# A second buffer for the gMLP's normalized rows, and a semaphore for each modulation store

### Which function is being tuned?

```python
for i in range(2):                          # layer 0: attention, layer 1: gMLP
    sh_m, sc_m, gt_m, sh_f, sc_f, gt_f = split(silu(c) @ ada_w[i] + ada_b[i], 6)
    h = x * (1 + sc_m) + sh_m
    y = attention(h) if i == 0 else chunked_spatial_gating(h)
    x = layer_norm(ALPHA * x + (1 + gt_m) * y, post_ln_g[i, 0], post_ln_b[i, 0])
    h = x * (1 + sc_f) + sh_f
    y = hierarchical_moe(h)                 # 32 experts, 2 per token
    x = layer_norm(ALPHA * x + (1 + gt_f) * y, post_ln_g[i, 1], post_ln_b[i, 1])

def chunked_spatial_gating(h):              # chunks of 128 rows
    u, v = split(gelu(h @ w_in + b_in)); v = layer_norm(v)
    return (u * (tril(w_s) @ v + b_s)) @ w_out + b_out
```

### What was edited?

The store of a modulation row has three semaphores in turn. The normalized rows of even gMLP tiles still go to `xnb[1]`, those of odd tiles to the second half of the tile `gtbm`, read as bf16. ScalarE waits for the transposes and the store of the tile two back. Before the first odd tile it waits until VectorE has folded the gate rows, which lie in `gtbm`, into the output weights.

```diff
+        xn1 = [xnb[1], gtb16[:, 1024:2048]]
...
-        st_mod = dsig("st_mod")
+        st_mod = dsig("st_mod", 3)
...
-                    turned(1, t - 2, xnb[1], 4)
+                    turned(1, t - 2, xn1[t % 2], 4)
...
-                    if t - 1 >= 1:
-                        act.wait_ge(*pe_fin.at(1, t - 2, 1))
-                        act.wait_ge(*st_xh.at(1, t - 2))
-                    xhat(1, t - 1, x_of(1, t - 1), xnb[1], 1)
+                    if t - 1 >= 2:
+                        act.wait_ge(*pe_fin.at(1, t - 3, 1))
+                        act.wait_ge(*st_xh.at(1, t - 3))
+                    if t == 1:
+                        act.wait_ge(*dve_v.at("fold", 3))
+                    xhat(1, t - 1, x_of(1, t - 1), xn1[(t - 1) % 2], 1)
...
-                    store_xh(1, t - 1, xnb[1])
+                    store_xh(1, t - 1, xn1[(t - 1) % 2])
```

### What did one profiled run look like?

One profiled execution on the slowest core, in us unless ns is written; L12 is line 12 of the kernel. 1 busy time (PEld: TensorE's weight loads), 2 busy tenths in 40 slices (PEclk: granted clock), 3 DMA queues, 4 the chain that ended last, 5 costly groups with the idle time before them and its releaser, 6 DMA issues.

```text
span 2104.2 us, 31267 instructions; the slowest of 8 cores (2049.5 to 2104.2 us)
## 1 busy us (share of the span) xinstructions
PE 1304.6 (62%) x9655; PEld 801.4 (38%) x9655; DVE 1221.4 (58%) x2519; ACT 645.5 (31%) x1255; POOL 541.2 (26%) x642
## 2 busy tenths in 40 slices
PE   1578767686117766556058988877976076777700
PEld 1244444454105544344024443433433055555500
DVE  3345665665516665464157757657664555767578
ACT  1335444443102221111023443424432032222233
POOL 2131002020314444333001111201202154444344
PEclk9878888898658888778569999989988588889955
DMA  9979987879967999989954888766767639889885
GB/s 149 184 140 143 99 120 101 111 100 92 127 75 194 248 243 260 203 207 232 195 137 70 171 158 138 122 135 150 128 129 112 206 109 284 265 252 253 255 306 197
DMA packets 92555, 357.76 MB, mean 170 GB/s; under 512 B 33700, under 2 KB 33700, under 8 KB 80693
## 3 DMA queue, kind: packets, MB, share of 16 engines
q0 software_dynamic: 50800, 194.72, 57.1%
q1 hardware_dynamic: 41578, 160.85, 25.2%
HBM read 449.25 MB, written 160.58 MB: 290 GB/s over the span
## 4 chain that ended last, share of the span: by engine, by line
DMA 27%; PE 26%; DVE 25%; issue 14%; ACT 4%; another core or an unknown queue 2%; POOL 1%; SPq 1%; DVEq 1%; POOLq 0%; ACTq 0%
PE bank L878 7%; DMA sb_W<-moe_w 7%; DMA sb_W<-ys 6%; PE bank L892 3%; DMA sb_A<-adaP 3%; DMA xh<-sb_xnb 2%; PE bank L730 2%; DMA ys<-sb_hT,sb_slots 2%; DMA xd<-sb_hT 2%; PE bank L634 2%; DVE sb_hT L1618 2%; DVE sb_hT L1598 2%; PE bank L981 2%; DVE sb_x L1386 2%
## 5 line engine op out<-in xcount | busy, mean ns | idle before, releaser
L878 PE MATMUL bank<-sb_hT,sb_W 128*128 128x256 bf16 x1984 | 294.2, 312 | 54.3 <-DMA sb_W<-moe_w 54.3
L878 PEld LDWEIGHTS bank<-sb_hT,sb_W 128*128 128x128 bf16 x1984 | 215.2, 111 | 102.9 <-issue 56.4
L1165 ACT ACTIVATE sb_hT<-bank,sb_H 128x256 bf16<-128x256 f32 x256 | 130.4, 562 | 348.7 <-PE bank L860 347.8
L1598 DVE TENSOR_SCALAR sb_hT<-bank,sb_H 128x256 bf16<-128x256 f32 x256 | 127.3, 539 | 136.7 <-PE bank L860 122.3
L1800 POOL TENSOR_TENSOR sb_rstdt<-sb_mvt,sb_eps_t 128x1 f32<-128x1 f32 x48 | 8.9, 185 | 583.4 <-DVE sb_mvt L1376 583.3
L981 PE MATMUL bank<-sb_W,sb_Z 128*128 128x512 bf16 x512 | 141.3, 426 | 13.1 <-ACT sb_Z L1202 13.1
L1095 ACT ACTIVATE sb_xnb<-sb_hT,sb_nmr,sb_rstdt 128x1024 bf16<-128x1024 f32 x32 | 39.7, 1240 | 336.5 <-DVE sb_nmr L1380 302.4
L860 PE MATMUL bank<-sb_ident,sb_hT 128*128 128x128 bf16 x512 | 49.0, 240 | 144.8 <-DMA sb_hT<-xh,sb_slots 83.6
L933 PE MATMUL bank<-sb_x,sb_Z 128*128 128x512 bf16 x512 | 131.1, 402 | 6.3 <-DVE sb_cact_rep L1701 3.4
L892 PE MATMUL bank<-sb_W,sb_R 128*128 128x512 bf16 x496 | 130.3, 407 | 0.7 <-DVE sb_hT L1618 0.3
L1930 POOL DMA_INDIRECT ys<-sb_hT,sb_slots x88 | 97.4, 1107 | 106.9 <-DVE sb_hT L1618 92.3
(11 more groups left out here) (271 smaller groups left out, 2787.7 us busy)
## 6 DMA issues: line engine op xcount, KB each, us to landing
wb<-moe_w POOLq DMA_DIRECT2D x38, 1536.0 KB, 18.8
sb_W<-wb SPq DMA_DIRECT2D x36, 1536.0 KB
sb_W<-moe_w POOLq DMA_DIRECT2D x26, 1536.0 KB, 55.6
sb_W<-ys SPq DMA_DIRECT2D x64, 512.0 KB, 8.3
sb_A<-adaP POOLq DMA_DIRECT2D x30, 512.0 KB, 9.6
sb_x<-xin SPq DMA_DIRECT2D x16, 512.0 KB, 10.1
xd<-sb_x SPq DMA_DIRECT2D x16, 512.0 KB
sb_x<-gmlp_w_inP POOLq DMA_DIRECT2D x8, 1024.0 KB, 24.8
```

The costliest lines, as they stand in the source:

```text
L878: ins = pe.matmul(banks[b][:, f * 256:(f + 1) * 256], wgu[:, k, fc:fc + 128], hTe[i][:, k, :], start=(k == 0), stop=(k == 7))
L1165: ins = act.activation(out=hTe[e % 2][:, k, :], in_=banks[0][:, k2 * 256:(k2 + 1) * 256], func=AF.Identity, scale=H1[haff][:, k:k + 1], bi ...
L1598: ins = dve.tensor_scalar(out=hTe[e % 2][:, k, :], in0=banks[1][:, k2 * 256:(k2 + 1) * 256], scalar1=H1[haff_i][:, k:k + 1], scalar2=H0[ha ...
```

### How fast was the old version?

| | before |
|---|---|
| time, median of 3 | 2065.41 us (2060.43 to 2099.05) |
| span of the profiled execution, slowest core (core 7) | 2104.2 us |
| spans of the 8 cores in it | 2049.5 to 2104.2 us |
| mean granted TensorE clock, die 0 / die 1 | 0.737 / 0.817 |
| TensorE busy | 1304.6 us (62%) |
| VectorE busy | 1221.4 us (58%) |
| ScalarE busy | 645.5 us (31%) |
| GpSimd busy | 541.2 us (26%) |
| HBM read, written | 449.25 MB, 160.58 MB |

### What was predicted before the run?

The prediction took a store's landing at the gMLP's end, not an engine, as the bound. The slowest core should gain 8 to 23 us, taken as 11: 2065 - 11 = 2054 us, 2034 to 2068 in 8 of 10 cases.

### Faster or slower?

The edit saved 0.83% of the run time.

| | before | after |
|---|---|---|
| time, median of 6 | 2069.53 us (2060.43 to 2099.05) | 2051.44 us (2048.84 to 2055.43) |
| after / before | | 0.9917, 95% interval 0.9889 to 0.9944 |
| span of the profiled execution | 2104.2 us (core 7) | 2053.9 us (core 3) |
| spans of the 8 cores in it | 2049.5 to 2104.2 us | 2004.5 to 2053.9 us |
| TensorE / VectorE busy | 1304.6 / 1221.4 us | 1295.3 / 1221.0 us |

The change made the kernel about 17 us faster (0.83% of 2069.5); the ratio compares fast executions of both kernels, and the two medians differ by 18.1 us. The profiled execution of before was the longest of its six, with die 0 at a granted clock of 0.737 beside 0.828 after, so the 50 us between the two spans are not the change's alone.

The account below looks back on a forecast made before the run.

Parts of the forecast that it names:

- The landing of a store bounds the gMLP's end: At the gMLP's end a store's landing, not an engine, bounds; on core 7 the normalizing activation waits 34.1 us.
- About 23 us on core 7, less than that in the usual execution, 11 us in sum: Last gMLP normalization: two buffers save about 23 us on core 7, at most 7.9 on core 5; 11 us taken.
- Unless the expert stage gives some back: After the gMLP: most of the saving should reach the end, unless the expert stage returns some; no separate size given.
- The modulation stores show no wait, and their semaphores are worth nothing: Attention stage: modulation stores, issued between 192 and 565 us, show no wait; their own semaphores are worth nothing.
- If the earlier finish makes the transfers of the next stage collide, 2075 us: Last stores, expert loads and weight casts collide, first experts' gathers come later: some 10 us more, 2075 us.

Follow-up runs that it names:

- second profile of before: The kernel before run once more with no edit, for a second profile: one run of 2100.3 us.

### Why the time came out as it did, and where the prediction was right and wrong

The main cause of the 17 us that a run shows is the second buffer for the gMLP's normalized rows. With it alone the kernel took 0.9955 of the time of before (0.9921 to 0.9989), about 9 us, while with the three semaphores alone it took 1.0004 (0.9960 to 1.0047). The whole change gave 0.9917 in the first measurement and 0.9925 on another chip. The 6 to 8 us between 0.9955 and these two were not assigned: they lie within the intervals.

**"The landing of a store bounds the gMLP's end": right.** Before, ScalarE, which writes a tile's normalized rows, waited for the store of the previous tile's rows on all eight cores, 7.9 to 38.3 us in one or two waits. After the change no core of the first profile waited for one (in the profile with the buffer alone, and in a second one of the whole change, one core of eight did, for 12.1 and 11.5 us). A second buffer for tile 14 alone also took the waits away and shortened the gMLP stage to 568 us in the profile, as against 579 to 590 us with one buffer and 561 to 575 with two throughout. Its time (0.9977, 0.9939 to 1.0015) is too uncertain to add to that, so that nearly all of the gain sits at the stage's end is read from the trace and not shown by the time.

**"About 23 us on core 7, less than that in the usual execution, 11 us in sum": the direction was right, the sum too small.** The forecast was 2054 us, the measurement 2051.44. That they lie so close is in part luck: the median of before came out at 2069.53 us in six executions instead of the 2065.41 of three, and the gain was 17 us and not 11. The forecast took the slowest core (34.1 us of waits, of which 23 were expected back) and the fastest (7.9 us) as bounds, and 11 was a choice between them. Over all eight cores these waits come to 199 us in that profile, 25 us a core, and in its repetition the same line again stood on all eight: they are the usual case, not that of a long execution. Nor do they explain why core 7 was the slowest: core 4 waited longest, 38.3 us, and ended 17 us ahead of it.

**"Unless the expert stage gives some back": it is given back, but before the experts compute.** From the last normalization to the first expert result the cores took 61 or 62 us with one buffer and 65 to 72 us with the second. What grew is the way of the token table, which GpSimd scatters to HBM and SyncE loads back. In the mean of the eight cores it took 4 us from the last scatter to the load's issue with one buffer and 7 to 8 us with the second, and from there to the table's first use 7 us with one and 7 to 12 us with the second. With the row buffer alone the growth shows in the chain of core 7, where the scatter and the load stand with 8.45 and 12.34 us, beside 3.39 and 2.85 us on core 4 of the second profile of before. The loads of the next experts' weights are queued just ahead of them. That these loads are what slows the table is likely, and no run separated it; it fits that with one buffer too the stretch took 65 and 66 us on the two cores whose waits for the row store had been the shortest of their profiles (7.9 and 10.9 us), though it also took 65 us on one core that had waited 25.8 us. The Trainium skill, "DMA: Bandwidth & Descriptors", section "Issuing engines are not separate DMA queues", says that transfers started by different engines run on the same 16 DMA engines and interleave. The trace agrees as far as it goes: a transfer of GpSimd and one of SyncE both took longer (from 3.39 to 8.45 us, and from 2.85 to 12.34 us).

**"The modulation stores show no wait, and their semaphores are worth nothing": the sum held, the reason was wrong.** The step that failed is the reading of the rows: the forecast had a count of three issues between 192 and 565 us and took the absence of a named releaser for the absence of a wait. On core 7 SyncE waited until 565 us for a store issued at 468 us; the chain has 44.26 us of that as "issue". Six of the eight cores waited so; on the other two the second store had landed 27 and 29 us behind its issue. The semaphores removed that wait and got nothing for it (1.0004), because the second store still landed no earlier, and SyncE now stood at the issue of the next row store instead: 33.85 us in the kernel after, 39.09 us with the semaphores alone. This jam ended 5 to 10 us behind the landing of the second store wherever that landing was recorded, and where the second store had landed in 28.7 us (core 6 with the semaphores alone) the row store right behind the third took 0.32 us. The norm rows' loads started 88 to 98 us behind the second store's issue in the mean of the eight cores, with one semaphore or three.

That these stores are on the path was shown by changing only the order in which they write HBM, 32 bytes at a time in place of 4: the time fell to 0.9851 (0.9797 to 0.9906), about 31 us, nearly twice the gain of the whole change under study. From the second store's issue to the first expert result the cores took 137 us in the mean with these pieces and 167 or 168 us before, and still 160 to 170 us where pieces of 4 bytes met neither wait nor jam. So most of what the stores cost is not SyncE's standing, and a forecast that had counted the wait would have found the smaller part. The same page of the Trainium skill, section "Rules for kernel authors", says of a strided last dimension that it becomes one descriptor per element and should be made contiguous. The trace agrees: with the 32-byte pieces the profiled core has 89867 DMA packets in place of 92555, and 31014 in place of 33700 are under 512 B. With 2688 packets less, in three stores of 4 KB among 358 MB, the kernel gained more than with the whole change.

The semaphores might still earn something beside the buffer. From the second modulation store to the first expert result it was 160 us in the first profile of the whole change, 8 us less than before, but 169 us in the second one, on another chip. No run settles it.

**"If the earlier finish makes the transfers of the next stage collide, 2075 us": the collision took place, in part.** The token table's two transfers did slow down, but by about 4 to 8 us in the mean of the cores, less than the stage gained.

### What carries over to other kernels?

A buffer that may be rewritten only after its store has landed needs a partner where the store meets heavy traffic, even if one buffer keeps up everywhere else; look at the end of the stage, where the weights of the next one are fetched. Giving transfers their own semaphores helps only if the queue behind them can move: ask first how many pieces the slow transfer has, and in what order it could be written to have fewer. An engine that only issues transfers shows its waits as gaps between its issues and as "issue" in the chain, so its queue is to be read in order of time, and on every core: here two cores of eight showed no wait, which told what the others waited for.

### What did the runs show of the hardware that was not expected?

- A store of 4 KB in 1024 pieces of 4 bytes, issued at 467 to 478 us beside other traffic, landed 27, 29, 96 and 96 us later on four cores (5, 3, 2 and 0) of one execution. Why two so different times occur is open. Written in 128 pieces of 32 bytes, such a store took 19.0 us from issue to landing (median of the three, core 5).
- A store of that kind that has not landed can hold up the issue of another. The third row store behind it took 33.85 us (kernel after, core 3) and 39.09 us (semaphores alone, core 3) to issue, and 0.32 us where it had landed.
- Transfers behind such a store can be slow without any wait at the issue: two loads of the norm rows took 57 us to land on core 3 of the first profile of before.
- The load of the token table, 2.76 and 2.85 us in the chains of before, took 7.78 and 12.34 us in those of the kernels with a second row buffer.
